# Pair loop: low-rank products on two array halves at once, spilled keys and reads scaled by GpSimd

### Which function is being tuned?

```python
r, k, v = token_shift(r), token_shift(k), token_shift(v)
kk = k_h * k_k
kk = kk * lax.rsqrt(jnp.sum(kk * kk, axis=-1, keepdims=True) + 1e-12)
for d, (lo_w, lo_a) in enumerate(((wf_lo, af_lo), (wb_lo, ab_lo))):
    logw = -softplus(-(decay_w0[d] + tanh(lo_w) @ decay_w2[d])) - 0.5
    decay = exp(-exp(logw))
    a = sigmoid(iclr_a0[d] + lo_a @ iclr_a2[d])
    k_d = k_h * (1 + (a - 1) * k_a_h)
    y_d = wkv_scan(r, decay, k_d, v, kk, a, reverse=(d == 1))
```

### What was edited?

The low-rank weights of direction 0 stand in the lower 64 rows and those of direction 1 in the upper 64. Each product now uses only its own 64 rows, and the two directions of one kind are issued one behind the other into different banks: the decay products of both directions together, the learning-rate products of both together. Direction 1 of the decay goes to banks 3 and 4, which the v projection writes later in the same pair; the learning-rate products of direction 1 go to banks 0 and 1. The orders on TensorE and ScalarE are changed accordingly: ScalarE's sigmoid of the second decay comes ahead of both learning rates.

The four products that fill `KRb` go from VectorE to GpSimd, which makes them one at a time, each waiting for the one before it.

```diff
-PAIR_STEPS = 40
+PAIR_STEPS = 31
+    LOW_RANK_BANKS = [[(5, 6), (5, 6)], [(3, 4), (0, 1)]]
...
 # GpSimd
+        def scale_reads(p, d, first):
+            def chunks(a):
+                return a.rearrange("p (n c) -> p n c", c=C)
+            pool.wait_ge(decay_factors, 2 * p + d + 1)
+            pool.wait_ge(keys_normed, p + 1)
+            pool.wait_ge(shifted, 3 * p + 2)
+            if not first:
+                pool.wait_ge(spilled_done, 16 * 5 * p)
+            f1, f2, kk3, r3 = chunks(e1), chunks(e2), chunks(kk), chunks(r_sh)
+            later = slice(TC // C, NCH)
+            k = [0]
+            for rows, own, other in ((LOW, LOW, HIGH), (HIGH, HIGH, LOW)):
+                for dst, a, f in ((KRb[rows, d, :, own], kk3[rows], f1[rows]), (KRb[rows, d, later, other], r3[rows], f2[rows, later])):
+                    k[0] += 1
+                    nc.gpsimd.tensor_tensor(dst, a, f, ALU.mult).then_inc(reads_scaled, 1)
+                    pool.wait_ge(reads_scaled, 8 * p + 4 * d + k[0])
+
-        def spills(p):
+        def spills(p, first):
             pool.wait_ge(vs_ready, 2 * p + 2)
             apart(pool)
             pool.dma_start(vs_dram[p], VSb.rearrange("p a b -> p (a b)")).then_inc(spilled_done, 16)
             for d in range(2):
+                scale_reads(p, d, first)
+                pool.dma_start(kr_dram[2 * p + d], KRb[:, d].rearrange("p a b -> p (a b)")).then_inc(spilled_done, 16)
                 pool.wait_ge(pair_dir_ready, 2 * p + d + 1)
                 apart(pool)
                 pool.dma_start(bk_dram[2 * p + d], BKb[:, d].rearrange("p a b -> p (a b)")).then_inc(spilled_done, 16)
-                pool.dma_start(kr_dram[2 * p + d], KRb[:, d].rearrange("p a b -> p (a b)")).then_inc(spilled_done, 16)
...
 # ScalarE
-                act.wait_ge(aux_products, 7 * p + [[1, 2], [4, 6]][d][which])
+                act.wait_ge(aux_products, 7 * p + [[1, 3], [2, 4]][d][which])
                 if which == 0 and (d or not first):
                     act.wait_ge(decay_sums, 2 * p + d)
...
-                bx, bc = (0, 1) if (d, which) == (1, 0) else (5, 6)
+                bx, bc = LOW_RANK_BANKS[d][which]
...
             if d or not first:
                 act.wait_ge(pair_dir_ready, 2 * p + d)
+                act.wait_ge(reads_scaled, 8 * p + 4 * d)
...
             if not first:
                 move_row(2 * p - 1)
+            aux(1, 0)
             aux(0, 1)
+            aux(1, 1)
...
             move_row(2 * p)
-            aux(1, 0)
             factors(0)
             move_parts(p, 1)
...
-            act.wait_ge(aux_products, 7 * p + 5)
+            act.wait_ge(aux_products, 7 * p + 6)
             nc.scalar.activation(gate[:, p, :], psum[2][:, 0:T], ACT.Identity).then_inc(aux_evacuated, 1)
-            aux(1, 1)
             factors(1)
...
 # VectorE, products(d)
-                link(nc.vector.tensor_tensor(KRb[lo, d, :, 0:DH], kk3[lo], f1[lo], ALU.mult))
-                link(nc.vector.tensor_tensor(KRb[hi, d, :, DH:P], kk3[hi], f1[hi], ALU.mult))
-                link(nc.vector.tensor_tensor(KRb[lo, d, TC // C:, DH:P], r3[lo], f2[lo, TC // C:], ALU.mult))
-                link(nc.vector.tensor_tensor(KRb[hi, d, TC // C:, 0:DH], r3[hi], f2[hi, TC // C:], ALU.mult))
...
 # VectorE, pair(p): ahead of the shift of r, and ahead of kk
+            if not first:
+                dve.wait_ge(reads_scaled, 8 * p)
...
 # TensorE
-        def low_rank(d, which, bx=5, bc=6):
+        def low_rank(which):
             src = [lo_w, lo_a][which]
-            nc.tensor.matmul(psum[bx][:, 0:T], lora[:, d, which, :], src[:, TC:TT], start=True, stop=True)
-            nc.tensor.matmul(psum[bc][:, 0:TC], lora[:, d, which, :], src[:, 0:TC], start=True, stop=True).then_inc(aux_products, 1)
+            for d, rows in enumerate((LOW, HIGH)):
+                nc.tensor.matmul(psum[LOW_RANK_BANKS[d][which][0]][:, 0:T], lora[rows, d, which, :], src[rows, TC:TT], start=True, stop=True)
+            for d, rows in enumerate((LOW, HIGH)):
+                nc.tensor.matmul(psum[LOW_RANK_BANKS[d][which][1]][:, 0:TC], lora[rows, d, which, :], src[rows, 0:TC], start=True,
+                                 stop=True).then_inc(aux_products, 1)
...
-            low_rank(0, 0)
+            low_rank(0)
...
             project(1, 2, None, 16 * p + 32)
...
+            parts_of_row(p, 0, first)
             pe.wait_ge(aux_evacuated, 6 * p + 1)
-            low_rank(0, 1)
-            parts_of_row(p, 0, first)
+            pe.wait_ge(projections_evacuated, 3 * p + 4)
+            low_rank(1)
+            pe.wait_ge(aux_evacuated, 6 * p + 2)
             project(2, 3, 4, 16 * p + 32)
             sum_of_parts(2 * p)
-            pe.wait_ge(aux_evacuated, 6 * p + 2)
+            pe.wait_ge(aux_evacuated, 6 * p + 3)
...
-            pe.wait_ge(projections_evacuated, 3 * p + 4)
-            low_rank(1, 0, 0, 1)
...
-            pe.wait_ge(aux_evacuated, 6 * p + 3)
-            low_rank(1, 1)
```

More of the change, by code:

```diff
@@ L341, in _layer @@
     vs_ready = sem("vs_ready")
+    keys_normed = sem("keys_normed")
+    reads_scaled = sem("reads_scaled")
     spilled_done = sem("spilled")
@@ L2203, in spills @@
                 pool.dma_start(bk_dram[2 * p + d], BKb[:, d].rearrange("p a b -> p (a b)")).then_inc(spilled_done, 16)
-                pool.dma_start(kr_dram[2 * p + d], KRb[:, d].rearrange("p a b -> p (a b)")).then_inc(spilled_done, 16)
-        spills(0)
+        spills(0, True)
         with pool.Fori(1, PAIRS) as p:
-            spills(p)
+            spills(p, False)
         for stage in later_stages["pool"]:
@@ L2312, in pair @@
             nc.scalar.activation(vraw[:, CO:CO + TC], psum[4][:, 0:TC], ACT.Identity).then_inc(projections_evacuated, 1)
-            act.wait_ge(aux_products, 7 * p + 3)
+            act.wait_ge(aux_products, 7 * p + 5)
             nc.scalar.activation(t2[:, TC:TT], psum[5][:, 0:T], ACT.Sqrt, bias=eps[:, 1:2])
@@ L2337, in _ @@
         act.wait_ge(pair_dir_ready, 2 * PAIRS)
+        act.wait_ge(reads_scaled, 8 * PAIRS)
         credit(act, conv_steps, 8)
@@ L2429, in cumulate @@
             def cumulate(d):
-                dve.wait_ge(aux_evacuated, 6 * p + [1, 4][d])
+                dve.wait_ge(aux_evacuated, 6 * p + 1 + d)
                 if d or not first:
@@ L2445, in products @@
                 dve.wait_ge(decay_factors, 2 * p + d + 1)
-                dve.wait_ge(aux_evacuated, 6 * p + [2, 6][d])
+                dve.wait_ge(aux_evacuated, 6 * p + 3 + d)
                 if not first:
@@ L2451, in products @@
                 k3 = chunks(t1)
-                f1, f2, f3, kk3, r3 = chunks(e1), chunks(e2), chunks(e3), chunks(kk), chunks(r_sh)
+                f2, f3 = chunks(e2), chunks(e3)
                 lo, hi = slice(0, DH), slice(DH, P)
@@ L2477, in pair @@
             shift(vraw, XO, T, v_sh, TC, C0_V, MP_V, MN_V).then_inc(shifted, 1)
-            dve.wait_ge(aux_evacuated, 6 * p + 3)
+            dve.wait_ge(aux_evacuated, 6 * p + 5)
             link(nc.vector.reciprocal(t2, t2))
-            link(nc.vector.scalar_tensor_tensor(kk, k_sh, pp[:, K_K:K_K + 1], t2, ALU.mult, ALU.mult))
+            if not first:
+                dve.wait_ge(reads_scaled, 8 * p)
+            nc.vector.scalar_tensor_tensor(kk, k_sh, pp[:, K_K:K_K + 1], t2, ALU.mult, ALU.mult).then_inc(keys_normed, 1)
+            dve.wait_ge(keys_normed, p + 1)
             products(0)
@@ L2486, in pair @@
             cumulate(1)
-            dve.wait_ge(aux_evacuated, 6 * p + 6)
+            dve.wait_ge(aux_evacuated, 6 * p + 4)
             nc.vector.tensor_copy(bias4, par[:, p + 1, W0_F:W0_F + 4]).then_inc(pair_biases, 1)
@@ L2648, in pair @@
             if not first:
-                pe.wait_ge(aux_evacuated, 6 * p)
-            low_rank(0, 0)
+                pe.wait_ge(aux_evacuated, 6 * p - 1)
+            low_rank(0)
             if not first:
@@ L2680, in _ @@
         pe.wait_ge(projections_evacuated, 3 * PAIRS + 3)
-        pe.wait_ge(aux_evacuated, 6 * PAIRS - 1)
+        pe.wait_ge(aux_evacuated, 6 * PAIRS)
         credit(pe, stage3_vector_done, 2)
```

### What did one profiled run look like?

How to read it: one execution, slowest core, us unless ns; L and a number is a source line. 1 busy time by engine, 2 the same in 40 slices (tenths; PEclk the granted TensorE clock), 3 DMA queues, 4 the chain that set the end, 5 groups by cost and what they waited for, 6 DMA issues and landing times.

```text
span 2208.2 us, 24689 instructions
## 1 busy us (share of the span) xinstructions
PE 1794.8 (81%) x8026; PEld 915.2 (41%) x8026; DVE 1300.3 (59%) x3384; ACT 623.7 (28%) x1490; POOL 1164.6 (53%) x1555
## 2 busy tenths in 40 slices
PE   7999999999887988989879677766777867777676
PEld 2544446878765534434434223222222322222222
DVE  1188854566546765556555655656656655755653
ACT  3265412444432332222222111122211222122121
POOL 2100004445533656666656666665666666666664
PEclk9999999999998999999989887898788888888898
DMA  7456355445276899999999999998999999999997
GB/s 239 142 190 239 125 189 138 112 102 130 56 259 242 295 347 365 391 388 378 386 350 372 362 371 367 377 363 327 367 372 368 374 366 370 378 365 358 374 364 290
DMA packets 282152, 659.63 MB, mean 299 GB/s; under 512 B 71248, under 2 KB 120496, under 8 KB 282032
## 3 DMA queue, kind: packets, MB, share of 16 engines
q0 software_dynamic: 150336, 552.67, 65.8%
q1 hardware_dynamic: 131696, 105.46, 16.1%
HBM read 635.49 MB, written 22.54 MB: 298 GB/s over the span
## 4 chain that ended last, share of the span: by engine, by line
PE 49%; issue 15%; DVE 15%; POOL 7%; another core or an unknown queue 6%; DMA 5%; ACT 3%; SPq 1%; DVEq 0%; POOLq 0%; ACTq 0%
PE banks L1987 23%; POOL arena L1588 6%; DVE arena L1927 4%; DMA arena<-in_peer_v_dram,arena 4%; PE banks L2694 4%; PE banks L2008 4%; PE banks L1116 3%; PE banks L555 2%; PE banks L2598 2%; PE banks L1489 2%; PE banks L1092 1%; DVE arena L955 1%; PE banks L1069 1%; PE banks L1135 1%
## 5 line engine op out<-in xcount | busy, mean ns | idle before, releaser
L1987 PE MATMUL banks<-arena 128*128 128x512 f32 x1984 | 991.0, 652 | 330.1 <-issue 263.5
L1987 PEld LDWEIGHTS banks<-arena 128*128 128x128 f32 x1984 | 396.1, 207 | 910.2 <-issue 850.4
L1927 DVE CUSTOM_DVE_ANT_0 arena<-arena,banks 128x1024 f32<-128x1024 f32 x512 | 614.5, 1216 | 219.5 <-DMA arena<-in_peer_u_dram,arena 180.6
L1588 POOL DMA_INDIRECT arena<-in_peer_v_dram,arena x504 | 473.2, 939 | 346.2 <-remote 144.2
L1588 POOL DMA_INDIRECT arena<-in_peer_u_dram,arena x512 | 482.6, 943 | 197.0 <-issue 145.5
L1641 ACT ACTIVATE arena<-arena 128x128 f32<-128x128 f32 x496 | 182.8, 398 | 893.0 <-remote 372.5
L1116 PE MATMUL banks<-arena 64*64 64x64 f32 (+1 forms) x2688 | 107.8, 230 | 8.4 <-POOL arena L787 3.5
L2598 PE MATMUL banks<-arena 128*128 128x512 f32 x224 | 111.6, 605 | 0.7 <-ACT arena L2256 0.7
L1116 PEld LDWEIGHTS banks<-arena 64*64 64x64 f32 x2688 | 95.1, 136 | 18.5 <-issue 4.4
L2694 PE MATMUL banks<-arena 128*128 128x512 f32 x192 | 86.8, 608 | 1.0 <-issue 1.0
L2008 PE MATMUL banks<-arena 128*128 128x384 f32 x256 | 85.5, 485 | 0.8 <-ACT arena L1351 0.8
(11 more groups left out here) (326 smaller groups left out, 2163.7 us busy)
## 6 DMA issues: line engine op xcount, KB each, us to landing
arena<-in_w_mod_dram SPq DMA_DIRECT2D x18, 1024.0 KB, 7.3
arena<-in_peer_wq_dram SPq DMA_DIRECT2D x16, 1024.0 KB, 10.8
arena<-in_w_in_dram SPq DMA_DIRECT2D x27, 512.0 KB, 8.0
arena<-in_peer_u_dram,arena POOLq DMA_INDIRECT x512
arena<-in_peer_v_dram,arena POOLq DMA_INDIRECT x512
arena<-in_w_mod_dram SPq DMA_DIRECT2D x3, 2048.0 KB, 11.3
bk_scratch<-arena POOLq DMA_DIRECT2D x8, 768.0 KB, 3.8
kr_scratch<-arena POOLq DMA_DIRECT2D x8, 768.0 KB, 6.1
```

What stands on the lines that cost most here:

```text
L1588: pool.indirect_dma_start(ring[:, j % RING, :], None, table, bass.IndirectOffsetOnAxis(ap=idx[:, hi % 4, j:j + 1].bitcast(U32), axis=0)).t ...
L1927: nc.vector.tensor_tensor_reduce(u_ring[:, j % RING, :], u_ring[:, j % RING, :], h2cur, 1.0, 0.0, ALU.mult, ALU.add, acts[:, h % 2, j:j + ...
L1987: m = nc.tensor.matmul(PO[h][:, :], diag[:, j % 4], v_ring[:, j % RING, 512 * h:512 * h + 512], start=hp == 0 and j == 0, stop=hp == HEADS ...
```

### How long did it take before?

| | before |
|---|---|
| time, median of 3 runs | 2196.52 us (2196.1 to 2211.37) |
| time of the profiled execution | 2210.35 us |
| its span | 2208.2 us |
| mean granted TensorE clock | 0.916 of full speed |
| busy: PE / PEld | 1794.8 us (81%) / 915.2 us (41%) |
| busy: DVE / ACT / POOL | 1300.3 (59%) / 623.7 (28%) / 1164.6 us (53%) |
| chain that ended last, by engine | PE 49%, issue 15%, DVE 15%, POOL 7%, DMA 5%, ACT 3% |

### What was predicted before the run?

VectorE was taken to bound the pair loop, TensorE the last pair's chain and the work behind it. Terms of -6, +3, +3 and +12 us gave +12 us, 2209 us, range 2194 to 2226 us.

### Did it help?

The edit cost 2.2% of the run time.

The kernel became slower. The changed kernel takes 2257.38 us (median of 10 runs, 2248.2 to 2263.39) and the kernel before 2208.93 us (10 runs in turns with it, 2196.1 to 2216.35): a ratio of 1.0224, with a 95% interval from 1.0196 to 1.0251. The forecast was 2209 us, with a range that ended at 2226 us: 12 us more than the 2196.52 us that three runs of the kernel before had given. Measured against ten runs of it the change costs 48.5 us, and the outcome (slower by over 1%) had been given a chance of 0.23.

The account below looks back on a forecast made before the run.

Parts of the forecast that it names:

- v comes too late: Later pairs: the v projection must follow direction 0's first sums, so VectorE stalls about 10 us a pair.
- that GpSimd's products would run hidden and take 6.6 us a pair off VectorE: Pair loop: four products leave VectorE, saving 3.3 us a direction; GpSimd's estimated 6.5 us a direction stay hidden.
- The prediction's other side: Second decay read early, v not held up: five savings of 3.3 us, 2180 us; faster by over 1% had 0.07.
- the stall itself: VectorE ahead of v in each later pair: about 10 us, with the v projection taking 10.4 us on TensorE.
- The last term: Last pair, sums to convolution products: the whole delay of v counts, about +12 us.
- The others: Earlier pairs, up to the convolution products: -6 us in the first, +3 us each in the second and third.
- VectorE set the pace of the loop: Pair loop: VectorE runs almost without a pause, some 48 us a pair, while TensorE works ahead.
- the halved low-rank products: TensorE in the pair loop: shorter by 2 us a pair, but off the path.
- almost nothing behind the loop gave the loss back: Behind the start of the convolution products: TensorE-bound work follows, and nothing gives the +12 us back.

Follow-up runs that it names:

- The low-rank part alone: The changed kernel with the four products of keys and reads back on VectorE, GpSimd only spilling: 2235.94 us, a ratio of 1.0176 to the kernel before.
- GpSimd's part alone: The kernel before with `KRb` made by GpSimd, low-rank products, banks and orders as before the change: 2218.51 us, a ratio of 1.0089.

### Why was the prediction wrong?

**The main cause of the loss was foreseen and is shown: v comes too late.** The change puts the decay product of direction 1 into the two banks that the v projection needs, and ScalarE may empty them only when VectorE has finished the sums of direction 0, because both directions share one sigmoid buffer. VectorE then has nothing to do until v is projected. The prediction said so and charged about 10 us a later pair for it. Given a sigmoid buffer of its own for direction 1, and otherwise only some tiles moved by 48 columns, the kernel took 2204.05 us (a ratio to before of 1.0026, 0.9995 to 1.0057) in place of 2257.38 us (1.0224), and the convolution products began at 274.18 us in place of 313.59 us; before the change it was 263.57 us. So that wait is 39.4 of the 50.0 us lost up to there. The idle time ahead of v, summed over the four pairs, tells the same: 11.1 us before, 48.1 us after, 11.3 us with the separate buffer, 48.9 us with GpSimd's products put back on VectorE and 11.1 us with GpSimd's products alone, the low-rank products left as they were.

**The step that failed: that GpSimd's products would run hidden and take 6.6 us a pair off VectorE.** The prediction gave GpSimd an estimated 6.5 us a direction, found room for that beside VectorE's other products, and credited the whole of what VectorE no longer does. But the products were not hidden: GpSimd took 8.54 us in direction 0 of the third pair, and VectorE's operations beside it grew. VectorE's products of that direction went from 10.20 to 11.66 us though four of eleven were gone. While GpSimd worked, VectorE's 0.96 us operations took 2.45, 1.90, 2.45 and 1.91 us, that is 1.49, 0.94, 1.49 and 0.95 us more: 4.9 us for GpSimd's four products, against 3.3 us saved. The growth goes up and down with the sizes of these products, which are 64x768 and 64x512 by turns. With GpSimd's products cut to eight columns each and all else as in the change, the same operations took 0.95 to 0.96 us and the direction 6.78 us. So the saving of 3.3 us a direction turned into a loss of 1.5 to 1.9 us, six times on the chain: about 10 us, which is nearly all of the 10.6 us that was left with the separate buffer. The prediction's other side, 2180 us if v isn't held up, fails by the same step: with the separate buffer v wasn't held up, and the kernel was no faster than before. GpSimd's products alone, with the low-rank products left as they were, made the kernel slower too, by a ratio of 1.0089 (1.006 to 1.0119).

The Trainium skill has a rule for this, in "SBUF — State Buffer", section "Who interferes with whom": VectorE and GpSimd share one pair of SBUF ports under an exclusive lock, and a VectorE instruction with two SBUF inputs contends with a GpSimd instruction that reads SBUF. This trace agrees, with the four operations at 2.45 and 1.90 us. The same section of the Trainium skill has `tensor_scalar` among those that can enter a two-port mode and then contend as well. No run shows which mode it ran in; in this trace it took 0.68 us where GpSimd's first product began 0.16 us behind it, and 2.26 us, in direction 1, where the two began within 0.05 us.

**A term that was mis-sized: the stall itself, 10 us forecast and 12.4 to 12.9 us measured in the second and third pair.** The forecast took the v projection's 10.4 us from a stretch in which TensorE had worked without a pause, at a granted clock of 1.00. Behind the new wait it had been idle for 12.53 us, and the table of stretches of the changed kernel (columns: span, busy time of each engine, granted clock, DMA share, GB/s) shows what that did:

```profile
226.90:232.20 5.30, 5.30 (x9) 2.87 (x10) 1.55 (x3) 3.15 (x6) 0.00 (x0) 0.50 0.35 85
232.20:240.30 8.10, 8.10 (x26) 4.69 (x25) 0.00 (x0) 0.00 (x0) 0.00 (x0) 0.96 0.00 0
```

The first 5.3 us ran at a granted clock of 0.50, that is 1.2 GHz, and the rest at 0.96, near 2.4 GHz; the projection took 13.37 us, 2.9 us more than forecast. In the last pair the stall was 11.48 us.

**The sum, term by term.** The prediction gave -6 us for the first pair, +3 for the second and third, and +12 for the last, +12 in all up to the convolution products. Measured were +5.6, +16.0, +16.2 and +12.3, together +50.0. The last term held, since in the last pair the convolution products start behind v and the gate, ahead of VectorE's products. The others fail mostly by GpSimd: 6.6 us credited and some 3.2 us lost in each of three pairs make 29 us of the 38 us. The longer stall makes about 5 us in the second and third pair, and a later v in the first pair about 2 us; 1.6 us of these 2 were there already at VectorE's first operation of the loop, and their cause is open.

**What held.** VectorE set the pace of the loop, the halved low-rank products are not seen to give anything on the path, and almost nothing behind the loop gave the loss back (2.8 us by the two traces).

### What carries over to other kernels?

Before a result is parked in a bank that a later product needs, look for what must happen before that bank can be emptied: here a shared buffer of 768 columns tied a projection to the end of another engine's sums. Work moved from VectorE to GpSimd should not be taken as hidden because VectorE has other operations to run meanwhile: it should be charged to those operations, here 4.9 us for 3.3 us saved. Whether it hides in a stretch in which VectorE waits, or beside an operation with one input such as the 4.95 us reciprocal, no run here shows. And a duration read from a busy TensorE is too short for the same matmuls behind a long wait, here 10.4 us against 13.4 us.

### What did the runs show of the hardware that was not expected?

- VectorE and GpSimd gained nothing from working at the same time in these products. A VectorE operation beside GpSimd's products grew by about 1.5 us or 0.95 us in turn, as GpSimd's products have 64x768 and 64x512 elements in turn, in every run with GpSimd's whole work (1.8 to 1.9 us for the first in direction 0 of the first pair).
- GpSimd's products of 64x8 elements took 729 ns in the mean beside VectorE's operations of 0.95 us, more than the 648 ns of its products of 128x256 elements elsewhere, and slowed VectorE by nothing that the trace shows. That they spend the time waiting for VectorE's turn would fit, and was not tested.
- After 12.53 us without work TensorE ran its next 5.3 us at 1.2 GHz, and the projection took 2.9 us more than at 2.4 GHz throughout.
- The low-rank part alone (+41.0 us up to the convolution products) and GpSimd's part alone (+14.5 us) together cost more than the whole change (+50.0 us). About 2.7 us of the 5.5 us are the table load of 1.28 us that comes onto the path between the two directions' exponentials when GpSimd makes the products alone (VectorE waits 3.65 us there in place of 2.30 us), and that the low-rank part's order takes out.
